# Start addresses of the SBUF tensors rounded to 32 bytes instead of 512 in a two-block transformer kernel

## The chip, the core and the metric

The kernel runs on one core of one Trainium2 chip. The metric is the device time of one execution in microseconds (us). The profile that the text quotes was taken in one such execution; its engines are TensorE (PE, with its weight loads shown apart as PEld), VectorE (DVE), ScalarE (ACT), GpSimd (POOL) and SyncE (SP). SBUF is the on-chip memory that all engines read; a tensor in it has the same byte offset in each of 128 partitions.

## What is computed

Two blocks are run one after the other on 256 tokens of width 1024, in float32. The first has a pooling layer and a stick-breaking attention layer, each with attention to 256 memory tokens and a gated MLP. The second has two attention mixers on one wide projection, and an MLP. Cut to what carries the time:

```python
# first block, twice (pool_layer, sb_layer)
proj = rmsnorm(x, g) @ w                              # 1024 -> 1024
x = x + concat([mixed, memory_attention]) @ w_out     # 1024 -> 1024
gate, up = split(rmsnorm(x, g2) @ w_gu)               # 1024 -> 2 * 2816
x = x + (silu(gate) * up) @ w_down                    # 2816 -> 1024
# second block
proj = rmsnorm(x, g3) @ w_in                          # 1024 -> 4288
mix = sigmoid(ga) * (o_a @ w_branch_a) + sigmoid(gb) * (o_b @ w_branch_b)
x = x + mix @ w_out
x = x + square(relu(rmsnorm(x, g4) @ w_mlp_in)) @ w_mlp_out   # 1024 -> 4096 -> 1024
```

Nearly all the work is these products of the 256 tokens with float32 weights, 163 MB in all, each read once from HBM.

## The kernel before

**Units of weights.** The weights come in units of 128 partitions x 2048 float32 (1 MB, 8192 bytes a partition). Four slots hold them. A slot has two halves: SP loads a unit into `raw`, which lies on the same bytes as `w_lo`; ACT rounds it to the shorter float format fp32r, still in 4 bytes, into `w_hi` (`split_hi`, L419; for the first two units in quarters, L514); DVE subtracts, in place, `w_lo = raw - w_hi` (`split_lo`, L907; quarters L1032). PE then makes each product as three passes, activation high part times weight high part, high times low, and low times high (`mult_pieces`, L1516; L1679, L1682 and L1685 for the first two units, L1592 for the last two). The stationary operand of a matmul is a 128x128 piece of the activations (`a_hi`/`a_lo`, `m_hi`/`m_lo` or `h_hi`/`h_lo`), the moving operand 512 columns of the weights, and the result one of 8 PSUM banks.

**Order.** Every engine's program is written by hand, in a fixed order; the ties between engines are semaphores. SP's load of a unit (`load`, L325) waits until PE has multiplied the unit that was in the slot (`s_mm`), four units earlier; ACT's split waits for the load, DVE's for ACT, PE for DVE (`s_lo`). The first loads of SP's queue are, in order: left half of x (L308), left and right half of unit 0 (L314), unit 1, right half of x, unit 2, the memory tokens (L341), unit 3, the pooling matrices (L344), and unit 4 (`mem_a`, L325, once unit 0 is multiplied). ACT's own queue loads the identity `ident` (L405) and the rows of norm gains `gamrow` (L406). PE runs a few products on a constant (`warm_up`, L1650) meanwhile, then turns `gamrow` (L1654) and the left half of x (L1634). ACT copies the gains (L485), rounds the first quarter of unit 0 (L514) and then writes `a_hi` (L444), which the first products (L1679) wait for.

**Placement.** `place` gives each tensor its byte offset, `first + 4 * at`, where `at` counts float32 columns. Behind each other lie `w_both` (16384 columns), `x_sb`, `a_hi`, `a_lo`, `m_hi`, `m_lo` (2048 each), `ident` and `ident_r` (128 each), `gam` (80) and `tiny` (256); then from `r1` on `h_hi`, `h_lo` (8192 each), and over these, at other times, the tensors made with `over` (`memx`, `poolM`, `stage`, `gamrow`, `relb`, `onehot`, `memPA`, `memPB`, `front`, `TT`, `strip` among them); from `r2` on `xn`, `kvm`, `pb`, `pt` and the rest. The first free byte that the compiler reports in this program (`nc.sbuf_base`) is 16481.

Of the kernel before, what the change touches and what calls it, by code (L numbers as in the profile page):

```python
# [16 lines left out]
P = 128  # L17
# [55 lines left out]
def build(nc, A):  # L73
# [3 lines left out]
    with ctx:  # L77
# [1 line left out]
            return ctx.enter_context(nc.semaphore(name))  # L79

        first = (nc.sbuf_base + 511) // 512 * 512
        plan = {"at": 0}

        def place(name, cols, dt=fp32, at=None):
            if at is None:
                at = plan["at"]
                plan["at"] += cols
            return nc.alloc_sbuf_tensor_at(name, [P, cols], dt, offset=first + 4 * at)
# [10 lines left out]
        ident_r = place("ident_r", P, f32r)  # L100
        gam = place("gam", NGROW + 2)
        tiny = place("tiny", 256)
        r1 = plan["at"] = (plan["at"] + P - 1) // P * P
        h_hi = place("h_hi", 32 * S, f32r)
        h_lo = place("h_lo", 32 * S, f32r)
        r2 = plan["at"]
# [2350 lines left out]
```

## Time and profile before

| | us |
|---|---|
| median of three runs (973.0 to 973.5) | 973.31 |
| the profiled execution | 973.31 |
| span of its profile, first to last instruction | 971.5 |
| outside the span | 1.8 |
| PE busy, of the span | 961.4 |
| DVE busy | 576.1 |
| ACT busy | 497.2 |

The span is what the profile covers; the time of the same execution is 1.8 us more, and equals the median of the three. Busy time of PE is the union of its matmuls, whose ends are modelled, so that 99% busy says that it rarely waited, not that it ran at its peak. The pitch, from the start of one matmul to the start of the next, is read from the times of the timeline.

### The profile page before, as it was taken

The numbers are of one execution on the slowest core, as the hardware profiler recorded it, in microseconds if no ns is written. First come the engines' busy times: TensorE is split into PE (matmuls) and PEld (weight loads), VectorE is DVE, ScalarE is ACT, GpSimd is POOL, SyncE is SP. The second block draws the span as 40 slices with busy tenths as digits, with TensorE's granted clock in tenths as the row PEclk, the third lists the DMA queues.
The fourth block names the chain that finished last, engine by engine and source line by source line (L and its number), as shares of the span: only waits on it lengthen the run. The fifth ranks groups of instructions, "written<-read, shape, count | busy, mean of one in ns | idle before, by whom it ended". The sixth has DMA issues, their size and how long they took to land.

```text
span 971.5 us, 12509 instructions
## 1 busy us (share of the span) xinstructions
PE 961.4 (99%) x4848; PEld 779.4 (80%) x4848; DVE 576.1 (59%) x846; ACT 497.2 (51%) x694; POOL 5.7 (1%) x13
## 2 busy tenths in 40 slices
PE   9999999999999999999999999999999999999996
PEld 7878888888888887888888888877777888888885
DVE  6553766655356465765655438588774676546444
ACT  6754544434345674644444337556675454445333
POOL 0000000000000000000000001000000000000000
PEclk9999999999999999999999999999999999999998
DMA  9715555455545420554555549443323455555551
GB/s 359 236 46 189 182 195 191 173 179 200 184 174 204 147 84 31 220 185 175 190 196 194 191 168 346 172 141 113 120 98 131 173 195 183 183 174 195 191 198 44
DMA packets 25926, 168.79 MB, mean 174 GB/s; under 512 B 2792, under 2 KB 3798, under 8 KB 6679
## 3 DMA queue, kind: packets, MB, share of 16 engines
q1 hardware_dynamic: 24412, 163.46, 47.6%
q0 software_dynamic: 1232, 4.57, 1.2%
q8 instruction: 32, 0.52, 0.2%
q10 hardware_dynamic: 235, 0.11, 0.0%
q14 instruction: 15, 0.12, 0.0%
HBM read 167.05 MB, written 1.08 MB: 173 GB/s over the span
## 4 chain that ended last, share of the span: by engine, by line
PE 98%; DVE 1%; ACT 0%; issue 0%; DVEq 0%; ACTq 0%
PE ps L1516 82%; PE ps L1634 2%; PE ps L2198 1%; PE ps L1863 1%; PE ps L2209 1%; PE ps L2310 1%; PE ps L2228 1%; PE ps L1755 1%; PE ps L1933 1%; PE ps L1746 1%; PE ps L1650 1%; PE ps L1592 1%; PE ps L2021 1%; PE ps L1718 0%; PE ps L1795 0%; PE ps L1765 0%
## 5 line engine op out<-in xcount | busy, mean ns | idle before, releaser
L907 DVE TENSOR_TENSOR w_both<-raw,w_both 128x2048 fp32r<-128x2048 f32 x149 | 339.8, 2285 | 187.6 <-ACT w_both L419 187.6
L1516 PE MATMUL ps<-w_both,a_hi 128*128 128x512 f32 (+1 forms) x1504 | 406.3, 392 | 0.6
L419 ACT ACTIVATE w_both<-raw 128x2048 fp32r<-128x2048 f32 x149 | 284.6, 1917 | 172.9 <-DMA raw<-in_down 41.8
L1516 PEld LDWEIGHTS ps<-w_both,a_hi 128*128 128x128 f32 x1504 | 275.4, 188 | 59.4 <-issue 5.9
L1516 PE MATMUL ps<-w_both,a_lo 128*128 128x512 f32 (+1 forms) x752 | 230.1, 387 | 0.0
L1516 PEld LDWEIGHTS ps<-w_both,a_lo 128*128 128x128 f32 x752 | 140.6, 188 | 29.8
L1516 PE MATMUL ps<-w_both,h_hi 128*128 128x512 f32 x576 | 154.8, 391 | 0.0
L1516 PEld LDWEIGHTS ps<-w_both,h_hi 128*128 128x128 f32 x576 | 107.5, 188 | 22.0
L1516 PE MATMUL ps<-w_both,h_lo 128*128 128x512 f32 x288 | 88.6, 389 | 0.0
L1516 PE MATMUL ps<-w_both,m_hi 128*128 128x512 f32 x256 | 71.4, 401 | 0.0
L600 ACT ACTIVATE mlp_a<-ps,tiny 128x256 f32<-128x256 f32 x44 | 18.5, 471 | 100.6 <-PE ps L1516 100.6
L1516 PEld LDWEIGHTS ps<-w_both,h_lo 128*128 128x128 f32 x288 | 54.1, 188 | 11.3
L1094 DVE SCALAR_TENSOR_TENSOR mlp_a<-ps,tiny,mlp_a 128x256 f32<-128x256 f32 x44 | 19.3, 479 | 69.9 <-ACT mlp_a L600 69.9
L1516 PEld LDWEIGHTS ps<-w_both,m_hi 128*128 128x128 f32 x256 | 46.7, 188 | 10.6 <-issue 1.8
L1516 PE MATMUL ps<-w_both,m_lo 128*128 128x512 f32 x128 | 39.6, 390 | 0.0
L444 ACT ACTIVATE a_hi<-ps,gam 128x256 fp32r<-128x256 f32 x48 | 19.0, 476 | 29.1 <-PE ps L1634 29.1
L945 DVE SCALAR_TENSOR_TENSOR a_lo<-ps,gam,a_hi 128x256 fp32r<-128x256 f32 x48 | 20.4, 477 | 15.8 <-ACT a_hi L444 15.7
L849 ACT ACTIVATE mlp_a<-ps,tiny 128x512 f32<-128x512 f32 x16 | 10.1, 685 | 38.2 <-PE ps L1516 38.2
L1516 PEld LDWEIGHTS ps<-w_both,m_lo 128*128 128x128 f32 x128 | 24.0, 188 | 5.3
L1418 DVE TENSOR_TENSOR mlp_b<-mlp_a 128x1024 f32<-128x1024 f32 x8 | 9.8, 1226 | 29.2 <-ACT mlp_a L849 29.2
L960 DVE TENSOR_TENSOR x_sb<-x_sb,ps 128x1024 f32<-128x1024 f32 x10 | 12.2, 1221 | 18.9 <-PE ps L1516 18.5
L810 ACT ACTIVATE prob<-prob,tiny 128x128 f32<-128x128 f32 (+1 forms) x48 | 21.2, 452 | 3.9 <-DVE tiny L1351 3.9
(262 smaller groups left out, 723.2 us busy)
## 6 DMA issues: line engine op xcount, KB each, us to landing
raw<-in_a_gu SPq DMA_DIRECT2D x22, 1024.0 KB, 4.7
raw<-in_b_gu SPq DMA_DIRECT2D x22, 1024.0 KB, 4.7
raw<-in_up SPq DMA_DIRECT2D x16, 1024.0 KB, 4.8
raw<-in_down SPq DMA_DIRECT2D x16, 1024.0 KB, 4.8
raw<-in_a_down SPq DMA_DIRECT2D x11, 1024.0 KB, 4.7
raw<-in_b_down SPq DMA_DIRECT2D x11, 1024.0 KB, 4.7
raw<-in_front SPq DMA_DIRECT2D x8, 1024.0 KB, 4.9
raw<-in_gates SPq DMA_DIRECT2D x8, 1024.0 KB, 4.8
```

The source lines that it names most:

```text
L419: A_(ring(w_hi, us)[:, 0:n], ring(raw, us)[:, 0:n], ACT.Copy).then_inc(s_hi, 1)
L444: ins = A_(ch(hi, c), src, ACT.Copy, scale=gam[:, g + c:g + c + 1])
L600: ins = A_(mlp_a[:, g0:g0 + 256], bank(2 * PAIR[G0[name] + bs] + T, 0, 256), ACT.Sigmoid, scale=rst[norm][:, T:T + 1])
L810: ins = A_(v, v, ACT.Exp, bias=nmax[e][:, T:T + 1], scale=-1.0, accum_out=rsum[e][:, T:T + 1])
L849: ins = A_(mlp_a[:, r0:r0 + 512], bank(2 * PAIR[G0["up2"] + bs] + T), ACT.Relu, scale=rst["mlp2"][:, T:T + 1])
L907: V.tensor_tensor(ring(w_lo, us)[:, 0:n], ring(raw, us)[:, 0:n], ring(w_hi, us)[:, 0:n].bitcast(fp32), ALU.subtract).then_inc(s_lo, 1)
L945: ins = V.scalar_tensor_tensor(ch(lo, c), src, gam[:, g + c:g + c + 1], h, ALU.mult, ALU.subtract)
L960: V.tensor_tensor(v, v, pair_banks(PAIR[G0[name] + nb]), ALU.add).then_inc(s_gdve, 1)
L1094: ins = V.scalar_tensor_tensor(dst[:, 256 * T:256 * T + 256], bank(2 * q + T, lo, lo + 256), rst[norm][:, T:T + 1], g[:, 256 * T:256 * T + ...
L1418: V.tensor_tensor(mlp_b[:, 1024 * (bs % 2):1024 * (bs % 2) + 1024], r, r, ALU.mult)\
L1516: ins = MM(ps[:, b + T, 0:wd], chT(parts[ap_], c, T), wp[wp_][:, off:off + wd], start=(c == first and pn == 0), stop=(c == last and pn == 2))
L1634: ins = nc.tensor.transpose(bank(4 + r, S * j + P * T, S * j + P * T + P), src(T)[:, P * c:P * c + P], ident[:, :])
```

## The change

Two roundings in the placement are altered. The base of all tensors is rounded up to a multiple of 32 bytes, not 512; and `r1`, where the second group begins, is no longer rounded up to a multiple of 128 columns (512 bytes).

```diff
-        first = (nc.sbuf_base + 511) // 512 * 512
+        first = (nc.sbuf_base + 31) // 32 * 32
@@
         tiny = place("tiny", 256)
-        r1 = plan["at"] = (plan["at"] + P - 1) // P * P
+        r1 = plan["at"]
         h_hi = place("h_hi", 32 * S, f32r)
```

With 16481 as the first free byte, `first` goes from 16896 to 16512. `r1` was at column 27264 and is now at 27216. So the byte offsets are:

| tensors | before | after | past a multiple of 512, before | after | past a multiple of 256, after | past a multiple of 64, after |
|---|---|---|---|---|---|---|
| `w_both` with `raw` | 16896 | 16512 | 0 | 128 | 128 | 0 |
| `x_sb`, `a_*`, `m_*`, `ident`, `gam` | | 384 less | 0 | 128 | 128 | 0 |
| `tiny` | 124736 | 124352 | 320 | 448 | 192 | 0 |
| `r1`: `h_hi`, `h_lo`, `memx`, `poolM`, `front`, `strip` ... | 125952 | 125376 | 0 | 448 | 192 | 0 |
| `r2`: `xn`, `kvm`, `pb`, ... | 191488 | 190912 | 0 | 448 | 192 | 0 |
| `memPB` (inside the `r1` group) | | 576 less | 0 | 448 | 192 | 0 |
| `onehot`, `memPA` (inside the `r1` group) | | 576 less | 128 | 64 | 64 | 0 |
| `gamrow` (inside the `r1` group) | | 576 less | 64 | 0 | 0 | 0 |

The first group moves by 384 bytes, the second by 576, so that the distance between them is 192 bytes less. No instruction, wait, size or queue is altered: the programs of PE, DVE, ACT, POOL and SP, compared row by row between the two builds, have the same rows in the same order.

## Rows read from the trace of the kernel before

**Rows 1.** Page: busy time by engine, share of the span, instructions.

```profile
PE 961.4 (99%) x4848; PEld 779.4 (80%) x4848; DVE 576.1 (59%) x846; ACT 497.2 (51%) x694; POOL 5.7 (1%) x13
```

**Rows 2.** Page: chain that ended last, by engine, then by line.

```profile
PE 98%; DVE 1%; ACT 0%; issue 0%; DVEq 0%; ACTq 0%
```

**Rows 3.** Waits, all engines: engine line waited for: us in total, times, longest.

```profile
ACT w_both L419 <- DMA raw<-in_down: 41.8, 12, 3.9
PEld ps L1516 <- issue: 7.6, 23, 0.5
...
PEld ps L1516 <- DVE w_both L907: 0.4, 2, 0.3
```

**Rows 4.** Groups of instructions (out<-in, count, busy, mean ns) and DMA issue (median landing).

```profile
L1516 PE MATMUL ps<-w_both,a_hi 128*128 128x512 f32 (+1 forms) x1504 | 406.3, 392 | 0.6
raw<-in_down SPq DMA_DIRECT2D x16, 1024.0 KB, 4.8
```

**Rows 5.** Timeline (start, length, what, idle before), last MLP product, 930 to 933 us.

```profile
930.49 1.92 ACT L419 ACTIVATE w_both<-raw 128x2048 fp32r<-128x2048 f32 x1 [3.61 <-DMA raw<-in_down]
930.78 1.07 PE L1516 MATMUL ps<-w_both,h_hi 128*128 128x512 f32 x4
931.69 0.61 PE L1516 MATMUL ps<-w_both,h_lo 128*128 128x512 f32 x2
932.44 2.29 DVE L907 TENSOR_TENSOR w_both<-raw,w_both 128x2048 fp32r<-128x2048 f32 x1 [3.23 <-ACT w_both L419]
```

**Rows 6.** Stretches: start:end, length, busy by engine, clock, DMA share, GB/s.

```profile
0.00:20.00 20.00, 18.54 (x75) 13.74 (x76) 11.35 (x22) 12.97 (x26) 0.20 (x4) 1.00 0.92 355
```

**Rows 7.** DMA issues at 0.75, 1.25, 2.60, 3.72, 4.72 us: KB, us to landing.

```profile
x_sb<-in_x SPq DMA_DIRECT2D x1, 512.0 KB, 4.2
raw<-in_in SPq DMA_DIRECT2D x1, 512.0 KB, 5.0
raw<-in_in SPq DMA_DIRECT2D x1, 1024.0 KB, 7.6
raw<-in_in SPq DMA_DIRECT2D x1, 1024.0 KB, 11.0
raw<-in_in SPq DMA_DIRECT2D x1, 1024.0 KB, 15.0
```

**Rows 8.** Timeline of the first 26 us: the steps that the first loads feed.

```profile
5.28 0.18 DVE L1020 TENSOR_TENSOR cw<-ident 60x30 f32<-60x30 f32 x1 [3.60 <-DMA gamrow<-in_gamma_rows]
6.54 0.63 ACT L514 ACTIVATE w_both<-raw 128x512 fp32r<-128x512 f32 x1
15.89 1.93 ACT L419 ACTIVATE w_both<-raw 128x2048 fp32r<-128x2048 f32 x1
20.86 1.94 ACT L419 ACTIVATE w_both<-raw 128x2048 fp32r<-128x2048 f32 x1
25.21 0.76 PEld L1516 LDWEIGHTS ps<-w_both,a_hi 128*128 128x128 f32 x4 [0.27 <-DVE w_both L907]
```

**Rows 9.** DMA by queue: packets, MB, share of 16 engines; 1.8 to 2.3, then 3.2 to 4.8 us.

```profile
q10 hardware_dynamic: 68, 0.03, 29.8%
q10 hardware_dynamic: 93, 0.04, 8.8%
```

**Rows 10.** By tile: ns min/median/max, first and last start; PE timeline rows at 7.46 and 52.62.

```profile
L1001 DVE TENSOR_SCALAR memPA<-memPA,tiny x8: 348/351/355, 62.0 to 65.9; 128x256 f32<-128x256 f32 x8
L1001 DVE TENSOR_SCALAR memPB<-memPB,tiny x8: 345/350/354, 367.0 to 378.2; 128x256 f32<-128x256 f32 x8
L466 ACT ACTIVATE memPA<-ps,tiny x8: 466/486/528, 60.8 to 64.6; 128x256 f32<-128x256 f32 x8
L466 ACT ACTIVATE memPB<-ps,tiny x8: 467/476/489, 365.8 to 376.5; 128x256 f32<-128x256 f32 x8
7.46 1.02 PE L1650 MATMUL ps<-pc 128*128 128x512 f32 x2
52.62 1.03 PE L1810 MATMUL ps<-onehot,relb 33*16 33x512 f32 x2
```

## The prediction

> **What bounds the kernel now.** I read first the busy times: PE works 961.4 of 971.5 us [rows 1]. Then the chain that ended last: 98% of it is PE, 1% DVE [rows 2]. So a change that leaves PE's own pace alone can act only where PE waits. The waits say how little that is: all weight loads of L1516 together stood idle 7.6 us for "issue" (nothing that the profile shows) and 0.4 us for DVE's split, in two places, and none of them for a DMA [rows 3]. ACT does wait for DMAs, 41.8 us in the last product alone [rows 3], but this is an engine that runs ahead of PE. How far ahead is seen in one unit there. Four matmuls take from 930.78 to 931.69, a pitch of 0.91 / 4 = 227 ns [rows 5]. A unit is 24 matmuls, 5.4 us, and three other units are multiplied between the moment when a slot is freed and the moment when its new unit is needed: 16.3 us. Landing takes 4.8 us [rows 4], ACT 1.92 and DVE 2.29 [rows 5]: 9.0 us. The margin is 7.3 us a unit, and a load could take 12.1 us, 2.5 times as long, before PE noticed. ACT's wait of 3.61 us there [rows 5] is the same slack seen from its side.
>
> The one stretch that lives on its DMAs is the start. In the first 20 us the 16 DMA engines are 92% busy and move 355 GB/s [rows 6], and every first load waits behind the one before.
>
> **The change, part by part.** It issues the same instructions, so there is nothing to remove or add; each could only take longer or shorter at its new address. After it every tensor still starts at a multiple of 64 bytes, the first group at 128 past a multiple of 256, the second at 192 past one.
>
> *Loads, steady state.* Nothing, whatever a row of the loads costs up to 2.5 times its price, by the margin above. If that cover were gone, each further us of a load would be a us for each of some 150 units.
>
> *Loads at the start.* Unit 3 is the tightest. It is issued at 4.72 us and lands 15.0 later, at 19.7 [rows 7]; ACT, after other work, takes it at 20.86, and this split does set PE's time: 0.27 us idle at 25.21 [rows 8]. So it may land 1.1 us later for nothing. Unit 2 lands at 3.72 + 11.0 = 14.7 and is taken at 15.89 [rows 7, 8], 1.2 us of slack. The left half of unit 0 lands at 1.25 + 5.0 = 6.25 and is taken at 6.54 [rows 7, 8], 0.3 us.
>
> What does a packet cost that lands off a 256-byte boundary? No large load shows it, and the nearest rows are two small ones of ACT's queue. `ident` starts on a multiple of 512: 68 packets took 29.8% of 16 engines over 0.5 us, 2.38 us, or 35 ns each. `gamrow` (0.04 MB, nearly all that this queue moved later) lands 64 bytes past one: 93 packets in 8.8% of 16 x 1.6 us, 2.25 us, or 24 ns each [rows 9]. So the displaced one is not dearer; the difference is that of two busy moments. I take 0 and, as the ends, 11 ns a packet either way. Up to unit 3 each DMA engine carries 104 packets (16 for each half of x and of unit 0, 8 for each of units 1 to 3, 16 for the memory tokens), so 104 x 11 = 1.1 us: just the slack, nothing exposed. Before the first split 32 packets an engine have passed, 0.35 us against 0.3: 0.05 exposed. `gamrow` itself, awaited until 5.28 us [rows 8] and sharing the engines with some 16 to 20 of these packets, could be 0.2 us late, and PE's turn of it, ACT's copy and its first split follow in series. So the start costs 0, between -0.2 and +0.25 us. The two slacks don't lie behind each other: PE is late by the larger, not by the sum.
>
> [...]
>
> *ACT and DVE.* A tensor of each kind stands in the kernel already: `memPA` starts 128 past a multiple of 512, `memPB` on one. DVE's 128x256 takes 351 and 350 ns, ACT's 486 and 476 [rows 10]. I take 0, with ends of 10 ns an instruction either way. Off the path it is covered by the margin: 149 splits of each engine have 7.3 us each. On the path lie about 10 at the start and 10 behind the last matmul: 0.2 us either way.
>
> *PE.* The moving operand, 512 columns of the weights, starts 128 bytes past a multiple of 512 from now on, and the stationary one 128 or 448 past. The only moving operand in the trace that is so displaced, with 512 columns, is `onehot`: its two matmuls take 1.03 us, the two warm-up ones of the same width on an aligned tensor 1.02 [rows 10]. I take 0 a matmul. The end is 0.01 / 2 = 5 ns more or less, and there are 148 x 24 = 3,552 such matmuls, so this end is 17.8 us wide; I hold it for rounding of the rows and give it a chance, below, rather than the range.
>
> *The last store* of 4 KB rows: 8 packets an engine, at 11 ns 0.1 us at most.
>
> The sum: the profiled execution's 973.31 (span 971.5 and 1.8 outside, equal to the median) plus 0 = 973.3, from 972.8 to 973.9 by the small ends. I put 0.1 on it for the side on which the start lies: **973.4 us**.
>
> **The rivals.** *A, displaced loads are slow (slower).* The first 19.0 us up to unit 3's landing hold, at 92%, 17.5 us of transfer. If rows that straddle boundaries took p more, unit 3 would be 17.5p late, less 1.1 us of slack: free up to p = 6.5%, and beyond 0.2% of the kernel (1.95 us) from p = 17.5% on. At p = 30%, 5.25 - 1.1 = 4.1 us, 977.4. For it: the start is the only place where PE hangs on a DMA, and all loads change at once. Against: 24 against 35 ns [rows 9]. In steady state it still costs nothing. Chance 8%, some 5 of them beyond 1.95 us.
>
> *B, the moving operand costs a step more (slower).* Each ns on 3,552 matmuls is 3.6 us: 976.9 at 1 ns, 991 at 5. Against: `onehot` [rows 10]; all starts are still multiples of 64. What weakens that row is that these two are of plain float32 and take about 0.5 us each, twice the pitch of the others. Chance 4%.
>
> *C, reads from equal offsets now collide (faster).* [...] Against: `a`, `m` and `w` keep their distances, and only `h` moves by 192 bytes against `w`. Chance 2%.
>
> That the change doesn't do what it says is excluded here: the two bases, 16896 and 16512, differ.
>
> **How the numbers follow.** The forecast has 86%. A measurement of this kernel tells about 0.2%, 1.95 us, from no change. Within: the forecast, and 3 of A's 8: with the edges, 88%. Slower: 5 of A, B's 4: 9%. Faster: C, and 1 for what I have not seen: 3%. The range takes the small ends (972.8 to 973.9), a spread of runs of 0.3, and A up to p = 14%, 1.35 us: 972.4 to 974.8.
>
> **What would show it.** In the profile of the changed kernel: the same pitch of 227 ns and PE busy within 1 us of 961.4 (against B and C); landing of the steady loads at 4.7 to 4.9 us, or, if longer, a shorter margin with PE unmoved; unit 3's landing before 20.8 us (against A), and PE's idle time at its split at most some tenths; DVE's and ACT's splits at 2.29 and 1.92 us. The prediction is wrong if landings in the first 20 us stretch by a fifth, or if one ns is added to each matmul.

## The result, and the profile after

The changed kernel takes 978.25 us (978.10 to 979.15, six runs), the one before, timed beside it, 973.40 (972.85 to 973.93): a ratio of 1.0051, with a 95% interval of 1.0041 to 1.0062. It is 4.9 us slower, beyond the prediction's range of 972.4 to 974.8. The profiled execution has a span of 976.6 us for 971.5.

The page of the changed kernel, its span, busy times, and chain by engine and by line:

```profile
span 976.6 us, 12509 instructions
PE 966.4 (99%) x4848; PEld 779.1 (80%) x4848; DVE 576.3 (59%) x846; ACT 497.0 (51%) x694; POOL 5.7 (1%) x13
...
PE 98%; DVE 1%; ACT 0%; issue 0%; DVEq 0%; ACTq 0%
```

Beside [rows 1, 2] only PE has moved: 5.0 us more of busy time, with the same instructions, and the same busy time of its weight loads. Its waits have not grown. The waits of the weight loads in the changed kernel:

```profile
PEld ps L1516 <- issue: 7.6, 23, 0.5
```

That is the 7.6 us of [rows 3], and what waits for DVE's split is still some tenths (below). So PE waits for nobody longer; its own matmuls come slower. Which ones, the groups of L1516 tell when shapes are kept apart (count, busy us, mean ns). The kernel before:

```profile
L1516 PE MATMUL ps<-w_both,a_hi 128*128 128x512 f32 x1472 | 401.4, 394 | 0.6
...
L1516 PE MATMUL ps<-w_both,h_hi 128*128 128x512 f32 x576 | 154.8, 391 | 0.0
...
L1516 PE MATMUL ps<-w_both,h_lo 128*128 128x512 f32 x288 | 88.6, 389 | 0.0
```

and the changed kernel:

```profile
L1516 PE MATMUL ps<-w_both,a_hi 128*128 128x512 f32 x1472 | 400.9, 394 | 0.5
...
L1516 PE MATMUL ps<-w_both,h_hi 128*128 128x512 f32 x576 | 158.3, 396 | 0.0
L1516 PE MATMUL ps<-w_both,h_lo 128*128 128x512 f32 x288 | 90.5, 395 | 0.0
```

The matmuls on `a` are as they were, those whose stationary operand lies in `h` are 5 to 6 ns longer. These are the three down projections, a quarter of the 3,552 matmuls on weights. The granted clock is 1.00 in both kernels there (700 to 950 us). Since the ends of matmuls are modelled, the pitch is the better measure. The timeline of the changed kernel at the place of [rows 5] (start, length, what):

```profile
930.83 1.09 PE L1516 MATMUL ps<-w_both,h_hi 128*128 128x512 f32 x4
931.76 0.63 PE L1516 MATMUL ps<-w_both,h_lo 128*128 128x512 f32 x2
932.23 1.09 PE L1516 MATMUL ps<-w_both,h_hi 128*128 128x512 f32 x4
```

Six matmuls take 1.40 us, 233 ns each, where it was 0.91 / 4 = 227. Over the neighbouring pairs with 512 columns on `h` in the trace whose starts are less than 300 ns apart (884 of them; 8 more are 300 to 320 ns apart in both kernels), the mean distance of their starts goes from 226.9 to 233.3 ns. The change is the same everywhere: a full series of six that the next one follows without a break, four matmuls on `h_hi` and two on `h_lo`, stands 131 times in each trace, and takes 1.360 us each time before and 1.400 each time after. There are 900 such matmuls (the two groups above and 36 of L1592): 900 x 6.4 = 5.8 us. On `a` the mean is 0.16 ns less than before (2,256 matmuls, -0.4 us) and on `m` 0.25 less (384, -0.1 us). And the last 24, with 256 columns, have become faster. L1592 at the end of the kernel before:

```profile
961.05 0.40 PE L1592 MATMUL ps<-w_both,h_hi 128*128 128x256 f32 x2
961.29 0.28 PE L1592 MATMUL ps<-w_both,h_lo 128*128 128x256 f32 x1
961.41 0.40 PE L1592 MATMUL ps<-w_both,h_hi 128*128 128x256 f32 x2
```

and of the changed one:

```profile
966.18 0.39 PE L1592 MATMUL ps<-w_both,h_hi 128*128 128x256 f32 x2
966.41 0.28 PE L1592 MATMUL ps<-w_both,h_lo 128*128 128x256 f32 x1
966.52 0.39 PE L1592 MATMUL ps<-w_both,h_hi 128*128 128x256 f32 x2
```

Three matmuls in 0.36 us before, 0.34 after: 120 and 113 ns each, -0.1 us for all 24. Together: 5.8 - 0.4 - 0.1 - 0.1 = 5.2 us, the span's 5.1.

The start, on which the prediction dwelt, does show later DMAs, and no loss. In the changed kernel unit 1 lands after 8.3 us, not 7.6 [rows 7], ACT waits for it, and the split of unit 3 is again what PE's load at 25.21 us waits for. Issue at 2.60, then ACT's and PEld's timeline:

```profile
raw<-in_in SPq DMA_DIRECT2D x1, 1024.0 KB, 8.3
```

```profile
10.93 2.20 ACT L514 ACTIVATE w_both<-raw 128x512 fp32r<-128x512 f32 x4 [0.68 <-DMA raw<-in_in]
...
25.21 0.76 PEld L1516 LDWEIGHTS ps<-w_both,a_hi 128*128 128x128 f32 x4 [0.33 <-DVE w_both L907]
```

The time on the clock, 25.21, is that of [rows 8] to the hundredth. That it agrees so well is chance: over those traces of the experiments below in which this load waits for the split, it starts between 24.74 and 25.46 us, in no order of placement.

### The profile page after: what moved, and what is told of

It reads as the page before. It is cut to its first block, busy times and chain, and to the rows that moved or that the text cites. A ratio compares the mean times of both kernels' runs of the same rounds, so it can differ in the third digit from the quotient of the medians.

```text
span 976.6 us, 12509 instructions
## 1 busy us (share of the span) xinstructions
PE 966.4 (99%) x4848; PEld 779.1 (80%) x4848; DVE 576.3 (59%) x846; ACT 497.0 (51%) x694; POOL 5.7 (1%) x13
## 4 chain that ended last, share of the span: by engine, by line
PE 98%; DVE 1%; ACT 0%; issue 0%; DVEq 0%; ACTq 0%
PE ps L1516 82%; PE ps L1634 2%; PE ps L2198 1%; PE ps L1863 1%; PE ps L2209 1%; PE ps L2228 1%; PE ps L2310 1%; PE ps L1755 1%; PE ps L1933 1%; PE ps L1746 1%; PE ps L1592 1%; PE ps L1650 1%; PE ps L2021 1%; PE ps L1718 0%; PE ps L1795 0%; PE ps L1765 0%
## 5 line engine op out<-in xcount | busy, mean ns | idle before, releaser
L1516 PE MATMUL ps<-w_both,a_hi 128*128 128x512 f32 (+1 forms) x1504 | 405.8, 392 | 0.5
L1516 PEld LDWEIGHTS ps<-w_both,a_hi 128*128 128x128 f32 x1504 | 275.3, 188 | 59.2 <-issue 5.8
L1516 PE MATMUL ps<-w_both,a_lo 128*128 128x512 f32 (+1 forms) x752 | 230.2, 387 | 0.0
L1516 PEld LDWEIGHTS ps<-w_both,a_lo 128*128 128x128 f32 x752 | 140.6, 188 | 29.6
L1516 PE MATMUL ps<-w_both,h_hi 128*128 128x512 f32 x576 | 158.3, 396 | 0.0
L1516 PEld LDWEIGHTS ps<-w_both,h_hi 128*128 128x128 f32 x576 | 107.5, 188 | 25.6
L1516 PE MATMUL ps<-w_both,h_lo 128*128 128x512 f32 x288 | 90.5, 395 | 0.0
L1516 PE MATMUL ps<-w_both,m_hi 128*128 128x512 f32 x256 | 71.3, 400 | 0.0
L1516 PEld LDWEIGHTS ps<-w_both,h_lo 128*128 128x128 f32 x288 | 54.0, 188 | 13.2
L1516 PEld LDWEIGHTS ps<-w_both,m_hi 128*128 128x128 f32 x256 | 46.7, 188 | 10.6 <-issue 1.8
L1516 PE MATMUL ps<-w_both,m_lo 128*128 128x512 f32 x128 | 39.6, 390 | 0.0
L1516 PEld LDWEIGHTS ps<-w_both,m_lo 128*128 128x128 f32 x128 | 24.0, 188 | 5.2
```

The lines of the kernel that those rows point to most:

```text
L1516: ins = MM(ps[:, b + T, 0:wd], chT(parts[ap_], c, T), wp[wp_][:, off:off + wd], start=(c == first and pn == 0), stop=(c == last and pn == 2))
```

## The experiments

The first question: is it where the tensors lie, or how they lie to each other? In the change `w`, `a` and `m` move together, `h` moves 192 bytes against them; and `h` alone starts off a multiple of 128 bytes. A distance is from here on the start of the stationary tensor less that of `w_both`, modulo 512 bytes, later modulo 256; the units, passes and chunks inside these tensors lie at multiples of 512. Mean pitches are of 512-column matmuls on a tensor, from the starts of neighbouring matmuls in the trace that are less than 300 ns apart. Each ratio is to the kernel before, timed beside it (medians of 972.96 to 973.35 us), with its 95% interval.

**Only the first rounding.**

```diff
-        first = (nc.sbuf_base + 511) // 512 * 512
+        first = (nc.sbuf_base + 31) // 32 * 32
```

> Only the first rounding is changed (base 16512, 128 past a multiple of 256); r1 is still rounded, so h_hi and h_lo keep their distance to w_both modulo 512, and both start 128 past. Theory distance (the pitch of a matmul depends on where the stationary tensor starts relative to the moving one): 227 ns pitch in all groups, mean 391 for h_hi, time 973.4, same as before. Theory absolute-128 (a stationary tensor must start on a multiple of 128 bytes): h starts on one here, so also 973.4. Theory loads (what was slow are loads off a 256-byte boundary): all weight loads are displaced as in the changed kernel, so 978.

Measured: 973.24 us, ratio 1.0002 (0.9993 to 1.0012). Pitch on `h` 226.9 ns. So displaced loads cost nothing here that can be measured, and the theory that they cost the 5 us is out.

**Only the second rounding.**

```diff
-        r1 = plan["at"] = (plan["at"] + P - 1) // P * P
+        r1 = plan["at"]
```

> Only the second rounding is changed: w_both, a and m stay on multiples of 512, h starts 192 bytes less than one. Theories distance and absolute-128 both: the h matmuls go from 391 to 396 ns mean, a pitch of 233 ns, time 978. Theory loads: weight loads are on boundaries, so 973.4.

Measured: 978.16 us, ratio 1.0053 (1.0036 to 1.0069); the whole loss. Pitch on `h` 233.3. Its unit 1 landed after 8.1 us although `raw` was on its old boundary. Over all the traces this landing takes 7.6 to 8.9 us where `raw` starts on a multiple of 256 bytes (five traces) and 7.7 to 8.5 where it doesn't (nine), so the later landing above isn't the alignment's either.

**All tensors moved together.**

```diff
-        first = (nc.sbuf_base + 511) // 512 * 512
+        first = (nc.sbuf_base + 31) // 32 * 32 + 64
```

> Everything is moved together to 64 bytes past a multiple of 128 (base 16576), r1 still rounded: the distances are those of before. Theory distance: pitch 227 ns everywhere, 973.4. Theory absolute-128: now a, m and h all start off a multiple of 128, and all 3,552 matmuls of 512 columns cost 6.4 ns more: 973.4 + 22.7 = 996.

Measured: 973.21 us, ratio 1.0002 (0.9992 to 1.0012); `a` 227.7, `m` 228.3, `h` 226.9, as before. None of `w`, `a`, `m` and `h` starts on a multiple of 128 here, and nothing is slower. Absolute alignment is out, and the distance remains.

**Scans of the distance.** Free columns ahead of `a_hi`, ahead of `m_hi`, and another `r1` give three distances in one kernel. All four have the base 16512 of the change. The first:

```diff
+        plan["at"] += 16
         a_hi = place("a_hi", KC * S, f32r)
         a_lo = place("a_lo", KC * S, f32r)
+        plan["at"] += 16
         m_hi = place("m_hi", KC * S, f32r)
@@
-        r1 = plan["at"] = (plan["at"] + P - 1) // P * P
+        r1 = plan["at"] = 213 * P + 48
```

> Base 16512; free columns are put in so that, counted modulo 512 from w_both, a starts at 64 bytes, m at 128, h at 192. Theory distance: the three groups get different pitches, from 213 to 240 ns in steps of 6.7 (the step from before to the changed kernel), and the time follows: some 2,256 matmuls on a, 384 on m, 900 on h. Theory absolute-128: a and h start off a multiple of 128 (192 and 320 past 512) and cost 6.4 ns more each, m doesn't: 973.4 + 3150 x 0.0064 = 993.

Measured: 988.31 us, ratio 1.0158 (1.0141 to 1.0175). All three groups came slower, also `m`, which starts on a multiple of 128; that alone rules the absolute-128 theory out, which also had the time too high (993). The groups on `a` and `m_hi` of this kernel (two lines further down in its code):

```profile
L1518 PE MATMUL ps<-w_both,a_hi 128*128 128x512 f32 x1472 | 408.8, 399 | 0.5
...
L1518 PE MATMUL ps<-w_both,m_hi 128*128 128x512 f32 x256 | 72.3, 404 | 0.0
```

The second, with 64 and 16 free columns and `r1` at 213 * P + 96:

 Theory tuned-away (some distance avoids the meetings): one of a and h falls to 220 or 213 ns, and a kernel with all three there would take 950 or less.

Measured: 979.83 us, ratio 1.0068 (1.0051 to 1.0084). `a` at 256 is back at its old pitch, `m` and `h` are slow, and none is faster than before. How often two reads meet in a matmul, and that a meeting costs 16 columns, is the theory's guess and shown by no run. What the traces show is the step: 1.400 for 1.360 us in a series of six, 6.7 ns a matmul.

The third, with 112 and 24 free columns and `r1` at 213 * P + 120:

> The distances near 0: a 64 bytes before w_both modulo 512 (448), m 32 bytes past, h 32 before (480). Theory collision: m and h lie between 227 and 233, a near 227 to 233; none under 226. Theory tuned-away: one of them under 222. If 64-byte lines are what meets, 32 bytes on either side differ by less than a whole step from 0 and 64.

Measured: 983.75 us, ratio 1.0110 (1.0093 to 1.0127). 32 bytes on either side of 0 cost as much as 64, 233.0 and 233.3 ns; so the last sentence of the expectation, on 64-byte lines, did not come true.

The fourth, with 24 and 16 free columns and `r1` at 213 * P + 56:

> Base 16512, distances modulo 256 not yet seen: a 96 bytes, m 160, h 224. Theory distance, period 256, floor at 0: h 233.3 as at 480 in the scan near 0; a and m between 229 and 233, nothing under 226.9; the kernel 983 to 992. Theory tuned-away: one under 222.

Measured: 994.12 us, ratio 1.0218 (1.0201 to 1.0235), a little above what was expected, since `a` came at 234.1 ns and `m` at 233.4.

The pitches of all of them, in ns:

| distance, bytes | on `a` | on `m` | on `h` |
|---|---|---|---|
| 0 (before) | 227.7 | 228.3 | 226.9 |
| 32 | | 233.0 | |
| 64 | 233.3 | | |
| 96 | 234.1 | | |
| 128 | | 232.6 | |
| 160 | | 233.4 | |
| 192 | | | 228.9 |
| 224 | | | 233.3 |
| 256 | 227.7 | | |
| 320 | | 233.4 | 233.3 (the change) |
| 384 | | | 232.6 |
| 448 | 229.3 | | |
| 480 | | | 233.3 |

The row at 256 is that at 0, 320 that at 64, 384 that at 128, 480 that at 224, and 448 is within half a ns of 192: the pattern repeats after 256 bytes. The columns differ by up to 1.4 ns at distance 0, but the usual pace is the same on all three: of the full series of six, 227 of 249 on `a`, 30 of 33 on `m` and all 131 on `h` take 1.360 us in the kernel before. Of the eight distances in steps of 32 bytes, 0 is the best and 192 the next. No distance falls under the pitch at 0, so "tuned-away" did not come true, and for the 512-column matmuls no faster version was to be had from placement in these steps. The times add up from the table: for the first scan 2,256 x 5.6 + 384 x 4.3 + 900 x 2.0 = 12.6 + 1.7 + 1.8 = 16.1 us, measured 15.2; for the fourth 14.4 + 2.0 + 5.8 = 22.2, measured 21.1.

**The period, by its own kernel.** `first` as in the change, and

```diff
-        r1 = plan["at"] = (plan["at"] + P - 1) // P * P
+        r1 = plan["at"] = 213 * P + 64
```

> Base 16512 as in the changed kernel, h 256 bytes past w_both modulo 512. The scans gave 227 ns at distances 0 and 256 and the same values at 64 and 320, and at 128 and 384. Theory distance with period 256: h pitch 227 ns, time 973.4. Theory distance with period 512 (a at 256 would then be a property of a): h pitch 233, time 979.

Measured: 973.17 us, ratio 1.0000 (0.9991 to 1.0010); `h` 226.9. The period is 256 bytes on `h` too. This is a repair of the change that keeps its smaller base: `r1` needs a multiple of 64 columns from `w_both`, not of 128.

**Whose accesses are they?** The placement alone can't tell PE's reads from the writes of ACT and DVE into `h` or the loads into `w`. So the next two leave every tensor where it is and shift what PE reads, in the unit loop and in L1592 (the second place is changed in the same way and not shown). Their products are made from shifted activations, so they serve only for timing:

```diff
+        def stat(t, c, T):
+            if t is not h_hi and t is not h_lo:
+                return chT(t, c, T)
+            at = c * S + T * P + (-48 if c + T else 16)
+            return t[:, at:at + P]
@@
-                            ins = MM(ps[:, b + T, 0:wd], chT(parts[ap_], c, T), wp[wp_][:, off:off + wd],
+                            ins = MM(ps[:, b + T, 0:wd], stat(parts[ap_], c, T), wp[wp_][:, off:off + wd],
```

> The placement is that of the kernel before; only the stationary slices that PE reads from h_hi and h_lo start 48 columns (192 bytes) earlier (the very first 16 columns later), which is 64 bytes past the moving operand modulo 256. So the products of the two down projections and the last one are made from shifted activations, and all who write h, and the loads, are where they were. Theory PE reads (the distance of the two addresses that PE reads is all that counts): h pitch 233 ns, 978.2. Theory writers (h at its new place is slow because ACT, DVE or loads write it or w there): 227 ns, 973.4.

Measured: 978.68 us, ratio 1.0059 (1.0042 to 1.0075); `h` 233.3 ns. The same in the changed kernel, with -16 and 48, brings the distance back to 0:

> The changed kernel as it is, but the stationary slices from h start 16 columns (64 bytes) earlier (the very first 48 later), so that they start on a multiple of 256 bytes from the moving operand; these products are made from shifted activations. Theory PE reads: h pitch back to 227 ns, 973.3. Theory writers: it stays at 233, 978.2.

Measured: 972.57 us, ratio 0.9996 (0.9987 to 1.0006); `h` 226.9 ns. The timelines of both at 930 us, first the kernel before with its reads shifted:

```profile
931.15 1.09 PE L1522 MATMUL ps<-w_both,h_hi 128*128 128x512 f32 x4
932.09 0.63 PE L1522 MATMUL ps<-w_both,h_lo 128*128 128x512 f32 x2
```

then the changed kernel with its reads shifted back:

```profile
930.21 1.07 PE L1522 MATMUL ps<-w_both,h_hi 128*128 128x512 f32 x4
931.11 0.62 PE L1522 MATMUL ps<-w_both,h_lo 128*128 128x512 f32 x2
```

Four matmuls take 0.94 us in the one, 0.90 in the other. What counts is the pair of addresses that PE reads: the cause was put into the kernel before and taken out of the changed one, each time without moving a tensor.

**Which matmul pays?** `h_lo` alone is put 64 bytes further, `h_hi` stays at distance 0:

```diff
         h_hi = place("h_hi", 32 * S, f32r)
+        plan["at"] += 16
         h_lo = place("h_lo", 32 * S, f32r)
```

> h_hi at distance 0, h_lo alone 64 bytes further. In each six matmuls four have h_hi and two h_lo as stationary operand. Theory next (what meets the moving read is the load of the NEXT stationary piece, which goes on beside it): slow (233 ns) are the matmul on h_hi before an h_lo one and the first of the two on h_lo; mean ns of the h_hi group up by a fourth of 6, of the h_lo group by half. Theory own (a matmul's own stationary piece matters): h_hi unchanged at 391, all h_lo slow, 395. Both: a third of the h matmuls, about 300 x 6.3 ns = 1.9 us, 975.3.

Measured: 976.45 us, ratio 1.0034 (1.0022 to 1.0047). The two groups (one line further down in this kernel's code):

```profile
L1517 PE MATMUL ps<-w_both,h_hi 128*128 128x512 f32 x576 | 157.0, 394 | 0.0
L1517 PE MATMUL ps<-w_both,h_lo 128*128 128x512 f32 x288 | 90.0, 394 | 0.0
```

Each theory expected a third of the matmuls to be slow, 1.9 us together; measured are 3.4 us. The pairs of `h_hi` followed by `h_hi` (436 in each trace) have a mean pitch of 231.4 ns, 227.0 in the kernel before. The full series of six from the place of [rows 5] on, first with `h_lo` displaced, then the kernel before:

```profile
930.47 1.08 PE L1517 MATMUL ps<-w_both,h_hi 128*128 128x512 f32 x4
931.39 0.63 PE L1517 MATMUL ps<-w_both,h_lo 128*128 128x512 f32 x2
931.85 1.09 PE L1517 MATMUL ps<-w_both,h_hi 128*128 128x512 f32 x4
```

```profile
930.78 1.07 PE L1516 MATMUL ps<-w_both,h_hi 128*128 128x512 f32 x4
931.69 0.61 PE L1516 MATMUL ps<-w_both,h_lo 128*128 128x512 f32 x2
932.14 1.07 PE L1516 MATMUL ps<-w_both,h_hi 128*128 128x512 f32 x4
```

Six take 1.38 us in the one and 1.36 in the other. Step by step, from start to start, in the mean of the 131 full series of each trace, in ns:

| from, to | before | `h_lo` 64 bytes further |
|---|---|---|
| first `h_hi`, second | 227.0 | 229.5 |
| second, third | 226.3 | 231.7 |
| third, fourth | 226.7 | 233.3 |
| fourth `h_hi`, first `h_lo` | 227.0 | 228.8 |
| first `h_lo`, second | 226.3 | 230.9 |
| second `h_lo`, first `h_hi` of the next series | 226.7 | 232.5 |

All six are longer, by 1.8 to 6.6 ns, also the first three, in which neither matmul reads `h_lo`, and the third is the longest. So both theories missed: "next" has only the fourth and the fifth longer, "own" only the fifth and the sixth. Why the first three lengthen too, no run shows.

**Steps under 32 bytes.** In all kernels so far every tensor starts on a multiple of 32 bytes; here the reads are shifted by less. Placement as before; `stat` shifts by -4 columns (60 for the first slice) on `a`, by -2 (62) on `h`, and leaves `m`:

> Placement as before. The stationary slices that PE reads from a_hi and a_lo in the unit loop start 4 columns (16 bytes) earlier, those from h_hi and h_lo 2 columns (8 bytes) earlier (each first one later by as much less 256 bytes), so the products on a and h are made from shifted activations. At eight distances in steps of 32 bytes 227 ns (at 0) was the lowest pitch. Theory floor at 0: a and h both above 226.9 and up to 234; if they are at 233, some 2,200 and 900 matmuls cost 6 ns more each, 992. Theory tuned-away, or lines coarser than 16 bytes: pitches stay at 227 (973.4) or go under 222 (960 or less).

Measured: 979.57 us, ratio 1.0068 (1.0051 to 1.0085). `h`, 8 bytes off, is at 233.3 ns, as bad as 64; `a`, 16 bytes off, at 228.0, nearly as good as 0. So half of the expectation of the floor at 0 held, for `h` and not for `a`. Why 16 bytes on `a` are harmless while 32 bytes on either side of 0 (on `m` and `h`) are not, is not explained.

## Why the prediction was wrong

**The bound, right.** PE sets the end, its waits are few, and a load has 7 us of margin. Nothing in the profile after speaks against it, and it is why the fault had to be sought in PE's own pace.

**Loads, right.** Steady loads land after 4.8 us as before, and the start costs nothing although unit 1 came 0.7 us later. Rival A did not come: with the base alone changed the time is 973.24. The 0.1 us that the sum puts on the start's side is shown by no run: with the base alone changed the ratio is 1.0002, and its interval, a thousandth (1 us) either way, is too wide to show or exclude it.

**ACT and DVE, right.** Their busy times moved by 0.2 us in opposite directions.

**PE, the step that failed.** "I take 0 a matmul" rested on one row, `onehot` against a warm-up product [rows 10]. That pair is not the same case: it is of plain float32 (the two matmuls of the row on `onehot` start 440 ns apart, the warm-up ones 432), its stationary operand is only 16 columns wide, and the lengths that the prediction compared have modelled ends. And it asked the wrong question. It compared absolute starts of the moving operand, where the runs show that absolute starts don't matter (973.24 and 973.21 with all of them moved together). In place of the 0, the traces show 6.4 ns on each of the 900 matmuls on `h`, 5.8 us. The table of offsets had the right one in it: three of the four groups keep their distance and one doesn't.

**Rival B, half right.** It said that a matmul would cost some ns more and priced one ns at 3.6 us, but on all 3,552 matmuls and for the moving operand's start. In its place: 6.4 ns on 900 of them, by the distance of the two reads. Its 5 ns on those 900 alone would have been 4.5 us.

**Rival C, the right quantity with the wrong sign.** It took reads from equal offsets for the ones that collide, and named `h` as the only tensor that moves against `w`. It was then used only for a gain. The runs show that for 512 columns equal offsets are the best case found (226.9 ns on `h`), and every other one seen is as good or worse. How much of the pitch at distance 0 is owed to the two reads no run shows, so the rival had no measured size. The measured one is the difference between distances: 1.400 for 1.360 us in the full series of six, 6.7 ns a matmul, a loss.

**What would show it.** The signs named were the right ones: "the same pitch of 227 ns and PE busy within 1 us of 961.4" failed, by 5 us, and "one ns is added to each matmul" was the named way to be wrong (5.0 us over 3,552 matmuls are 1.4 ns).

**The chances.** The forecast's 86%, A's 8, B's 4, C's 2 and 1 for the unseen add up to 101, not 100; nothing in the forecast hangs on it. B and C, which both looked at PE's reads, had 6 between them.

## What to carry to other kernels

In this kernel, whose matmuls follow each other without a gap, the start of the stationary tensor less that of the moving one is part of the cost: with 512 moving columns the pitch is lowest at multiples of 256 bytes, 226.9 to 228.3 ns, and at the other distances in steps of 32 bytes it is 1.6 to 6.4 ns more on the same tensor. Rounding the starts of all tensors to one common multiple bought this by accident, and packing them tighter lost it (5.1 us of the span); so when a placement is changed, list which pairs of operands change their distance, not only which starts are aligned. When a pure change of placement moves the time, compare the pitch of matmuls by tensor before looking for waits.

## What the runs showed of the hardware

- The pitch of fp32r matmuls with 128x128 stationary and 512 moving columns depends on the distance of the two operands in SBUF modulo 256 bytes: 226.9 to 228.3 ns at 0, 228.9 and 229.3 at 192, 232.6 to 234.1 at 32, 64, 96, 128, 160 and 224, at a granted clock of 1.00. In the full series of six on `h` it is 226.7 and 233.3 ns at 0 and 64. With 256 moving columns (24 matmuls at the end, on `h`) it went the other way, in the mean 120 ns at 0, 114 at 64, 118 at 128 and 192, 117 at 224: what is best differs between the two widths.
- The weight loads on `h` are recorded with a mean of 187 to 188 ns at every distance; only the pitch of the matmuls shows it.
- The longer pitch on `h` is there without DVE's splits too: in the last product, after DVE's last split has ended (951.1 us before, 955.5 after), the remaining matmuls on `h` with 512 columns have a mean pitch of 226.7 ns before (41 pairs) and 233.3 after (43). That it is a meeting of PE's two reads, of the stationary and of the moving operand, is inferred from the two kernels with shifted slices (233.3 ns with the reads at 64, 226.9 with them back at 0); what the two share no run shows.
- Large loads that land 128 or 192 bytes past a 256-byte boundary cost this kernel nothing that can be measured (ratios 1.0002 and 1.0002, each a thousandth either way).
